# Routing two token tiles as one batch, and index products one expert step later

### What is the reference?

```python
glog = (t @ wg) + bg                       # (512, 4): one group per token
_, gsel = lax.top_k(glog, 1)
elog = ((t @ we) + be).reshape(T, 4, 4)    # (512, 16) expert logits
elog_g = jnp.take_along_axis(elog, gsel[:, :, None], axis=1)[:, 0]
top_v, top_i = lax.top_k(elog_g, 2)        # two experts of that group
top_w = jax.nn.softmax(top_v, axis=-1)
combine = jnp.einsum('tk,tke->te', top_w, one_hot(gsel * 4 + top_i, 16)) * pg[:, None]
for e in range(16):
    y = (jax.nn.silu(t @ w_gate[e]) * (t @ w_up[e])) @ w_down[e]
    out = out + combine[:, e:e + 1] * y
```

### Which lines change?

VectorE adds the first three output tiles and normalizes each at once; tiles 0 and 1 are then routed together by `route_pair` and placed by `place_pair`, each operation on both tiles. The selections of groups 0 and 1 for these tiles are made there; those of groups 2 and 3 for all tiles, and of group 1 for tiles 2 and 3, are made between the weight splits of the first expert step. TensorE computes both tiles' logits inside the last projection tile, and the index products of groups 1 to 3 go from the middle of expert 0's step to the step of expert 1; their results use one PSUM bank.

```diff
-        IDX_BANK = (2, 4, 7, 3)
+        IDX_BANK = (2, 7, 7, 7)
...
+            def route_pair(l):
+                pair = slice(0, 2)
+                dve.wait_ge(logits_full, TT * l + 2)
+                gl = lg[:, pair, 0:GROUPS]
+                cand, score, first = wide[:, pair, :], e_score[:, pair, :], picks[:, 0, pair, :]
+                best = [low[:, pair, k] for k in range(3)]
+                link(v.tensor_tensor(lg[:, pair, :], ps[:, 4, 0:2 * NR].rearrange("p (t n) -> p t n", t=2),
+                                     bc(b_route[:, l, :], 1, P, 2, NR), ALU.add))
+                link(v.tensor_reduce(top_g[:, pair], gl, AX, ALU.max))
+                link(v.tensor_tensor(g_cand[:, pair, :], gl, bc(top_g[:, pair], 2, P, 2, GROUPS), ALU.is_equal))
+                link(v.scalar_tensor_tensor(out=g_cand[:, pair, :], in0=g_cand[:, pair, :], scalar=1000.0,
+                                            in1=bc(iota16[:, E - GROUPS:E], 1, P, 2, GROUPS), op0=ALU.mult, op1=ALU.add))
+                link(v.tensor_reduce(best[0], g_cand[:, pair, :], AX, ALU.max))
+                link(v.tensor_tensor(g_miss[:, pair, :], g_cand[:, pair, :], bc(best[0], 2, P, 2, GROUPS), ALU.not_equal))
+                for t in range(2):
+                    link(v.scalar_tensor_tensor(out=e_score[:, t, :]..., in0=bc(g_miss[:, t, :], 2, P, GROUPS, PER_GROUP),
+                                                scalar=-BIG, in1=lg[:, t, GROUPS:NR]..., op0=ALU.mult, op1=ALU.add))
+                for k in range(2):
+                    top = top_v[:, k, pair]
+                    link(v.tensor_reduce(top, score, AX, ALU.max))
+                    link(v.tensor_tensor(cand, score, bc(top, 2, P, 2, E), ALU.is_equal))
+                    link(v.scalar_tensor_tensor(out=cand, in0=cand, scalar=1000.0, in1=bc(iota16[:, :], 1, P, 2, E),
+                                                op0=ALU.mult, op1=ALU.add))
+                    link(v.tensor_reduce(best[1 + k], cand, AX, ALU.max))
+                    if k == 0:
+                        link(v.tensor_tensor(first, cand, bc(best[1], 2, P, 2, E), ALU.is_equal))
+                        link(v.scalar_tensor_tensor(out=score, in0=first, scalar=-2 * BIG, in1=score,
+                                                    op0=ALU.mult, op1=ALU.add))
+                link(v.tensor_tensor(cand, cand, bc(best[2], 2, P, 2, E), ALU.is_equal))
+                v.tensor_tensor(member[:, pair, :], cand, first, ALU.add).then_inc(picks_ready, 2)
+
+            def place_pair(l):
+                pair = slice(0, 2)
+                dve.wait_ge(rank_full, (TT + 1) * l + 2)
+                link(v.scalar_tensor_tensor(out=place[:, pair, :],
+                                            in0=ps[:, 4, RANK0:RANK0 + 2 * E].rearrange("p (t n) -> p t n", t=2), scalar=1.0,
+                                            in1=member[:, pair, :], op0=ALU.add, op1=ALU.mult))
+                for t in range(2):
+                    v.tensor_scalar(sel_first[:, t, :], slot_iota[:, 0:CAP], place[:, t, 0:1], None,
+                                    ALU.is_equal).then_inc(first_sel_ready, 1)
...
 # VectorE, mixer_norm
-                for t in range(2):
+                for t in range(3):
                     add_output(l, 1, t)
                     scaled(n, t)
-                route_tile(l, 0)
-                add_output(l, 1, 2)
-                place_tile(l, 0)
-                for g in range(4):
-                    select(g, (0,))
-                scaled(n, 2)
-                route_tile(l, 1)
+                route_pair(l)
                 add_output(l, 1, 3)
-                place_tile(l, 1)
-                for g in range(4):
-                    select(g, (1,))
+                place_pair(l)
+                for g in range(2):
+                    select(g, (0, 1))
                 scaled(n, 3)
...
 # VectorE, experts
-                for g in range(1, 4):
-                    select(g, (2, 3)).then_inc(sel_ready, 1)
+                splits(c0 + 6)
+                select(1, (2, 3)).then_inc(sel_ready, 1)
                 splits(c0 + 8)
-                for g in range(1, 4):
-                    slot_tokens(l, g)
+                select(2, range(TT)).then_inc(sel_ready, 1)
+                splits(c0 + 9)
+                select(3, range(TT)).then_inc(sel_ready, 1)
                 splits(c0 + 10)
                 copy_xgT(n0 + 1, 1)
...
                 step(1, n0 + 1, 1, step_chunk(l, 1), None, None, with_y=False)
+                for g in range(1, 4):
+                    slot_tokens(l, g)
...
 # TensorE, project_out
-                        if midway and m == 3:
+                        if midway and m == 2:
...
-                    if t in (1, 2):
+                    if t == 2:
                         pe.wait_ge(first_sel_ready, TT * l + t)
...
-                tile(1, 2, midway=lambda: logits(0))
+                tile(1, 2)
                 turn_h(n, 1)
+                def first_logits():
+                    logits(0)
+                    logits(1)
+                tile(1, 3, midway=first_logits)
+                turn_h(n, 2)
                 ranks(0)
-                tile(1, 3, midway=lambda: logits(1))
-                turn_h(n, 2)
                 ranks(1)
                 gather_first(0)
                 logits(2)
...
 # TensorE, experts
                 gate_or_up(0, 0, c0, None, midway=lambda: pe.wait_ge(xgT_dve, n0 + 1))
-                for g in range(1, 4):
-                    slot_index(l, g)
                 gate_or_up(1, 0, c0 + 4, None, midway=lambda: turn_xg(n0 + 1, 1, landed(l, 1)))
-                def step(n, u, c, i, landed_next, first=False, last=False):
+                def step(n, u, c, i, landed_next, first=False, last=False, indices=False):
                     gate(n, u, c, i)
                     turn_act(n - 1)
                     gate_or_up(1, u, c + 4, i)
+                    if indices:
+                        for g in range(1, 4):
+                            slot_index(l, g)
                     if not last:
                         turn_xg(n + 1, 1 - u, landed_next)
                     down(n - 1, 1 - u, c + 8, i, first)
```

More of the change, by code:

```diff
@@ L1192, in route_tile @@
                                        op0=ALU.is_equal, op1=ALU.add).then_inc(picks_ready, 1)
+            def route_pair(l):
[13 more added lines that the diff above has]
+                for t in range(2):
+                    link(v.scalar_tensor_tensor(out=e_score[:, t, :].rearrange("p (g j) -> p g j", g=GROUPS),
+                                                in0=bc(g_miss[:, t, :], 2, P, GROUPS, PER_GROUP), scalar=-BIG,
+                                                in1=lg[:, t, GROUPS:NR].rearrange("p (g j) -> p g j", g=GROUPS),
+                                                op0=ALU.mult, op1=ALU.add))
[9 more added lines that the diff above has]
+                        link(v.scalar_tensor_tensor(out=score, in0=first, scalar=-2 * BIG, in1=score,
+                                                    op0=ALU.mult, op1=ALU.add))
+                link(v.tensor_tensor(cand, cand, bc(best[2], 2, P, 2, E), ALU.is_equal))
+                v.tensor_tensor(member[:, pair, :], cand, first, ALU.add).then_inc(picks_ready, 2)
@@ L1812, in experts @@
                     n = n0 + e
-                    step(n, e % 2, step_chunk(l, e), None, landed(l, e + 1), first=(l == 0 and e == 1))
+                    step(n, e % 2, step_chunk(l, e), None, landed(l, e + 1), first=(l == 0 and e == 1),
+                         indices=(e == 1))
                 with pe.Fori(0, E // 2 - 2) as i:
```

### Where does the old version spend its time?

The page is one execution under the profiler, slowest core; times in us unless marked ns, Lnnn a source line. Parts: engine busy times, 40 slices in busy tenths (PEclk is TensorE's granted clock), DMA queues, the critical chain, the costliest instruction groups (busy, mean ns, idle before and its releaser), DMA issues.

```text
span 1217.3 us, 15272 instructions
## 1 busy us (share of the span) xinstructions
PE 1093.8 (90%) x5316; PEld 830.8 (68%) x5316; DVE 873.7 (72%) x1135; ACT 658.2 (54%) x811; POOL 108.8 (9%) x157
## 2 busy tenths in 40 slices
PE   5999995796999999999994599999999999999980
PEld 4776774475887777777773587887887777777750
DVE  5254555366478999999995645245779999999974
ACT  5133444344236888888883322213348888888851
POOL 2000000021010000000001300000100000000005
PEclk8999997798988999999997799999979999999995
DMA  8632222003218999999992833323159999999935
GB/s 300 183 128 69 79 78 69 18 1 136 72 69 290 388 398 406 402 397 401 409 413 93 323 104 101 107 69 107 62 203 366 396 394 407 402 394 400 419 148 207
DMA packets 78607, 286.36 MB, mean 235 GB/s; under 512 B 16631, under 2 KB 16631, under 8 KB 62172
## 3 DMA queue, kind: packets, MB, share of 16 engines
q1 hardware_dynamic: 66236, 241.64, 52.1%
q0 software_dynamic: 8592, 30.95, 7.7%
q10 hardware_dynamic: 3728, 13.11, 2.8%
HBM read 266.79 MB, written 20.20 MB: 236 GB/s over the span
## 4 chain that ended last, share of the span: by engine, by line
PE 86%; DVE 5%; ACT 3%; issue 2%; DMA 2%; POOL 1%; ACTq 0%; POOLq 0%; SPq 0%; DVEq 0%; PEldq 0%
PE ps L1478 26%; PE ps L1480 25%; PE ps L1479 25%; PE ps L1754 2%; PE ps L1460 1%; PE ps L1569 1%; PE ps L1615 1%; PE ps L1687 1%; DMA arena<-y_rows_dram,arena 1%; PE ps L1590 1%; ACT w_split L589 1%; PE ps L1708 1%; DVE arena L927 1%; DVE x_sb L1252 1%; PE ps L1778 1%
## 5 line engine op out<-in xcount | busy, mean ns | idle before, releaser
L906 DVE TENSOR_TENSOR w_split<-ring,w_split 128x1024 fp32r<-128x1024 f32 x452 | 540.2, 1220 | 81.8 <-ACT w_split L589 69.4
L589 ACT CAST w_split<-ring 128x1024 fp32r<-128x1024 f32 x452 | 472.6, 1052 | 214.9 <-PE ps L1480 211.7
L1478 PE MATMUL ps<-w_split,hT 128*96 128x512 f32 (+1 forms) x960 | 386.8, 403 | 11.4 <-DVE hT L1300 6.2
L1479 PE MATMUL ps<-w_split,hT 128*96 128x512 f32 (+1 forms) x960 | 380.3, 396 | 0.0
L1480 PE MATMUL ps<-w_split,hT 128*96 128x512 f32 (+1 forms) x960 | 380.2, 396 | 0.0
L1478 PEld LDWEIGHTS ps<-w_split,hT 128*96 128x96 f32 (+1 forms) x960 | 163.0, 170 | 71.6 <-DVE hT L1300 6.6
L1480 PEld LDWEIGHTS ps<-w_split,hT 128*96 128x96 f32 (+1 forms) x960 | 162.4, 169 | 62.2
L1479 PEld LDWEIGHTS ps<-w_split,hT 128*96 128x96 f32 (+1 forms) x960 | 163.1, 170 | 56.6
L1478 PE MATMUL ps<-hT,w_split 128*128 128x512 f32 (+1 forms) x384 | 146.4, 381 | 6.0 <-issue 4.1
L1480 PE MATMUL ps<-hT,w_split 128*128 128x512 f32 (+1 forms) x384 | 143.9, 375 | 0.0
L1479 PE MATMUL ps<-hT,w_split 128*128 128x512 f32 (+1 forms) x384 | 143.8, 375 | 0.0
(11 more groups left out here) (201 smaller groups left out, 861.0 us busy)
## 6 DMA issues: line engine op xcount, KB each, us to landing
ring<-in_exp_w_gate SPq DMA_DIRECT2D x64, 1024.0 KB, 11.0
ring<-in_exp_w_up SPq DMA_DIRECT2D x64, 1024.0 KB, 5.1
ring<-in_exp_w_down SPq DMA_DIRECT2D x64, 1024.0 KB, 11.2
ring<-in_w_in_even SPq DMA_DIRECT2D x14, 1024.0 KB, 12.1
y_rows_dram<-arena ACTq DMA_DIRECT2D x32, 384.0 KB, 6.9
ring<-in_w_in_odd SPq DMA_DIRECT2D x12, 1024.0 KB, 5.4
ring<-in_w_out_even SPq DMA_DIRECT2D x4, 1024.0 KB, 5.1
h_rows_dram<-arena POOLq DMA_DIRECT2D x8, 512.0 KB, 4.1
```

The lines of the kernel that those rows point to most:

```text
L589: s.copy(hi_of(c), raw(c)).then_inc(hi_ready, 1)
L906: v.tensor_tensor(lo_of(c), raw(c), hi_of(c).bitcast(F32), ALU.subtract).then_inc(lo_ready, 1)
L1478: mm(out, a[0], b[0], start=start, stop=False)
L1479: mm(out, a[1], b[0], start=False, stop=False)
```

### What were the times without the change?

| what | before |
|---|---|
| time, median of three runs | 1220.52 us |
| profiled execution, its own time | 1219.09 us |
| its span | 1217.3 us |
| mean granted TensorE clock | 0.939 |
| TensorE busy | 1093.8 us (90%) |
| VectorE busy | 873.7 us (72%) |
| ScalarE busy | 658.2 us (54%) |
| GpSimd busy | 108.8 us (9%) |
| chain that ended last, TensorE / VectorE / ScalarE | 86% / 5% / 3% |

### What did the forecast say?

TensorE was taken to bound the kernel, with 90% of the span and 86% of the chain of waits. The terms, 2 x (0.15 + 0.4 - 0.15) = +0.8 us, gave 1221.3 us, within 1217.5 to 1225.0.

### Did it help?

The edit cost 0.59% of the run time.

| | before | after |
|---|---|---|
| time, median of seven runs each | 1220.48 us | 1227.58 us |
| ratio after / before, 95% interval | | 1.0059 (1.0044 to 1.0073) |
| profiled execution, its own time | 1219.09 us | 1228.97 us |
| its span | 1217.3 us | 1227.1 us |
| mean granted TensorE clock | 0.939 | 0.928 |

The account below looks back on a forecast made before the run.

Parts of the forecast that it names:

- No selection saved where it counts: Between the placing and the normalization of tile 3: four selections before and four after, so the change drops none there.
- Logits done near 340.5, the pair routed by 344.9: Layer 0 routing: both logits issued inside the last projection tile; some 20 operations on two tiles take about 4.3 us.
- Last output tile added at 345.10 as before, the normalization of tile 3 unmoved, 0 to 0.3 us a layer: Routing: the pair is ready when the last output tile is added, so transposes still start near 350.8; 0 to +0.3 us.
- The index products leave one place and return in another, TensorE's work the same: First expert step: 2.1 us of index products leave and return one step later, with TensorE's work the same.
- VectorE's copy of expert 1's rows late by 0.4 us a layer: First expert step: ten selections instead of six; copy done about 381.0, TensorE wants it at 380.6, +0.4 us a layer.
- Joining small products to others saves 0.1 to 0.2 us a layer: TensorE's small products, joined to others, were to save 0.1 to 0.2 us a layer, entered in the sum as 0.15.
- The unmoved transposes: Behind the routing in layer 0, transposes were still to start near 350.8, at 0 to +0.3 us a layer.
- the clock as a risk in the other direction only: Clock between 358 and 374: if kept full in both layers, about 2 x 2.4 us would go, giving 1216.5 us.

### Why was the prediction wrong?

I forecast 1221.3 us (1217.5 to 1225.0), about no change; the change measured 1227.58 us against 1220.48 us. The main cause is TensorE's clock: the change joins small products into two longer runs, and with each, in both layers, the granted clock falls to its lower level while TensorE has large products to do. With both runs broken up and VectorE's work kept, the kernel took 1221.29 us instead of the changed kernel's 1227.22 us on the same chip, where the kernel before took 1218.17 us: 5.9 us of 9.05 us.

- **No selection saved where it counts: right.** I counted four selections ahead of the last tile's normalization before and after; the chain has 1.87 us for them in both.
- **Logits done near 340.5, the pair routed by 344.9: right.** They were at 340.65 and 345.07. Twenty operations on two tiles cost VectorE 4.4 us.
- **Last output tile added at 345.10 as before, the normalization of tile 3 unmoved, 0 to 0.3 us a layer: wrong.** It was added at 346.58. In layer 0, behind the 3.5 us run of two tiles' logits, eight large products of the same projection tile started 0.43 us apart instead of 0.23 us: 1.6 us. Layer 0 got 0.8 us of it back, since the transposes and the gather that had run at the lower clock at 350.75 now had the full one; layer 1 kept 3.0 us. Moving tile 0's logits back into the tile before, VectorE untouched, brought the full clock back in both layers and the routing stage from 37.2 and 38.8 us to 36.7 and 36.8 us; the kernel's time, 1.0047 of before (1.0029 to 1.0065), isn't told apart from the changed kernel's 1.0059. With the pair routed and the index products at their old place the kernel took 1222.84 us, 3.2 us above before.
- **The index products leave one place and return in another, TensorE's work the same: wrong, and this costs about as much.** Their number is the same. But at the old place large products stood between them (2.1 us) and the transposes of the next expert's rows; at the new one the transposes follow at once, 2.8 us of small products in one piece, and the next eight large products are slow: 1.6 us a layer. Moving the index products alone made the kernel before 2.7 us slower (ratio 1.0026, 1.0015 to 1.0036). Spreading them over expert 1's step, VectorE untouched, brought the changed kernel to 1.0019 of before; its trace has 3.1 us of that gain in this stage and 1.5 us in the routing of layer 1, which the edit doesn't touch.
- **VectorE's copy of expert 1's rows late by 0.4 us a layer: right.** TensorE's waits are 0.4 and 0.3 us. The size hangs on TensorE's speed. In one trace of the kernel with both runs broken up, the large products at the start of layer 0's experts, ahead of this copy, all ran at the full clock, and the wait was 1.8 us; in one of the kernel before with the index products moved alone, at the same speed but with six selections instead of ten, there was none. So ten selections can take back part of what the clock gives.
- **Joining small products to others saves 0.1 to 0.2 us a layer: this is the step that failed.** I put a gain of 0.15 us a layer for fewer switches between small and large products, and nothing for what the clock does behind a longer run; the runs showed a loss in its place, the 5.9 us above for both layers. The unmoved transposes and TensorE's unchanged work above rest on the same steady clock. I named the clock as a risk in the other direction only, as a way to gain 4.8 us; the rows with products 0.43 us apart behind a stretch of small ones were in my hand.

The Trainium skill, page "TensorE: Matmul & The Clock Gate", section "What's actually happening", says that a hardware monitor sets the clock by how busy TensorE has been recently, at one of two rates. The starts 0.23 and 0.43 us apart are the two levels, 2.4 and 1.2 GHz. The same page's section "HAM oscillation — how this bites in real kernels" tells of clocks that fall in idle gaps between groups of matmuls. No idle gap stood ahead of the new falls here: the profile counts TensorE busy for 10.00 of 10.00 us from 336 to 346 us in layer 0, and the clock fell all the same behind small products.

Still open: about 3 us remain when both runs are broken up (ratio 1.0024, 1.0010 to 1.0037). 1.1 us of it is in the routing of layer 1 by the trace, where breaking up the logits brought a wait of 0.6 us for ScalarE's copy; the rest has no place that I can show. VectorE's ten selections made the 1.8 us wait in one layer of that trace; with the index products at their old place the same ten delayed nothing. What they cost in the median was not tried alone.

### What carries over to other kernels?

When small matmuls are moved, look at what stands next to them: a move that leaves the count and every wait the same can join two short runs to one long one, and the large products behind it pay at half clock. Read the granted clock stage by stage in the trace before, find which runs of small products are already followed by a drop, and don't count on the clock behind a run that gets longer. No length was shown to be safe. Breaking such a run with large products that are there anyway can be cheap, but look at the waits it brings: the index products in three places brought none, the logits in two places 0.6 us a layer.

### What did the runs show of the hardware?

- The granted clock fell to half while the profile showed TensorE busy throughout: behind 3.5 us of logits (128x20 products), in layer 1 before their end in three of the four, in every one of the four kernels that had them in one piece, in both layers, and behind 2.1 us of index products (128x1) with 0.7 us of transposes at once behind, in every one of the four kernels that had that order, in both layers. The 2.1 us of index products with large products behind them, as before and in the kernel that put them back, had no such drop.
- How long the lower clock lasts behind the same run differs: behind the logits of layer 1 the stage took 38.8 us in three kernels and 37.25 us in a fourth with the same instructions there. In the kernel before, some 5 us of small products (transposes, gather, logits) from 345.27 and from 876.06 us had the next transposes at the lower clock in layer 0 (1.60 us) and at the full one in layer 1 (1.09 us).
- VectorE's small operations took about the same for one tile and for two: the pair's operations on 128x32 took 0.19 us each and started 0.22 us apart, those of one tile on 128x16 took 0.17 to 0.23 us.
